# Hybrid attention layer on eight cores: from tile 7 on, the SiLU gate product as two GpSimd operations behind the query norms in place of one VectorE operation

## The chip, the cores and the metric

The kernel runs on all 8 cores of one Trainium2 chip. Each core takes one half of the query tiles of one of the four batches (core c: batch c // 2, and of each pair of 128-row tiles the one of its parity), so all cores do the same amount of work with no exchange between them. The metric is the device time in microseconds of the slowest core. A profile is one execution seen by the hardware profiler on its slowest core; times in it count from the first instruction.

## What is computed

One pre-normalised projection feeds two groups of attention heads, and each group's output is multiplied by its own SiLU gate path before one output projection and the residual:

```python
    h = rms_norm(x, norm_gain)
    proj = jnp.einsum('bsd,dc->bsc', h, w_in)
    (q_n, kc, vc, ks, vs, kw, vw, gate_logits, z_n,
     q_d, k_d, v_d, qi, ki, wi, z_d) = split_columns(proj, IN_WIDTHS)
    ...
    o_nsa = g[..., 0:1] * o_cmp + g[..., 1:2] * o_sel + g[..., 2:3] * o_win
    o_nsa = o_nsa.reshape(B, S, NSA_WIDTH) * jax.nn.silu(z_n)
    ...
    o_dsa = o_dsa.reshape(B, S, DSA_WIDTH) * jax.nn.silu(z_d)
    mixed = jnp.concatenate([o_nsa, o_dsa], axis=-1)
    return x + jnp.einsum('bsc,cd->bsd', mixed, w_out)
```

Group A has a compressed branch ("cmp"), a branch over selected blocks ("sel") and a sliding window ("win"); group B ("dsa") attends to the 256 keys that a small indexer scores highest. The two z parts are 512 columns each. SiLU is written here as silu(z) = (tanh(z/2) + 1) * z/2.

## The kernel before, in words

After a first phase over all keys a core works through 16 query tiles of 128 rows, j = 0 to 15. For each tile TensorE goes through steps of 128 keys, in the order dsa(i), sel(i), cmp(i+1), win(i+1) (list `STEPS`); dsa and sel have 2i+2 steps each, so later tiles are longer. Between the steps TensorE does pieces of other jobs, placed by hand in the table `FILL`: the transposes and projections that prepare tile i+2 ("xT", "qi", "q", "z"), the transposes of the queries, and the output projection "out" of tile i-1, whose eight pieces are spread up to the second last window step. ScalarE takes the exponential of each step from PSUM, reads the finished jobs out (table `READS`), and runs `x_front` (L1046), the sum of squares of the next x tile, at a fixed place: behind the exponential of the second window step (table `X_FRONT`, from tile 7 on).

VectorE goes, for each i, through: `residual(i-2)` (L1438, waits for "out"), the factors and the block selection of tile i, the index scores of tile i+1 (L1172), a bracket, 11 search passes over all scores of the tile (`search_pass`, L1355; the pass itself is L1359, its two small steps are L1169), and the mask `negd` (`mask_keys`, L1366), for which TensorE's dsa steps of the tile wait. The passes grow by 256 columns with each tile.

GpSimd goes, for each i, through: `x_norm(i+2)` (L1527), a wait for VectorE's index scores, `mix_global(i-1)` (L1590) and `mix_local(i)`, then `index_query(i+2)`, `query_gains(i+2)` and two `q_norm(i+2, w)` (L1552), whose last instruction writes `qrd`. All its two-input operations go through one helper and have the line L1525. `ordered` waits for an instruction before the next one is issued.

The SP queue issues the loads in a fixed order: for each i the store of the tile before, its residual rows, two masks, then `load_x2(i+3)` (L591, x rows into `xt`) and `load_cs2(i+3)`.

The gate product: for tiles j < 7 ScalarE writes SiLU(z) of both PSUM banks straight into the gate buffer `Zs`. From tile 7 on (`TANH_FROM`), `read_out_job` writes tanh(z/2) into `zt`, which shares its memory with the normalised x (`xn_b`) and its transpose (`hT_b`), and z/2 into `xt`, the buffer of the x tile:

```python
                if kind == "z" and j >= TANH_FROM:
                    act(zt.rearrange("p (a b) -> p a b", b=512), FF[:], AF.Tanh, scale=0.5)
                    e.wait_ge(g_xn, j + 1)
                    act(xt[:].rearrange("p (a b) -> p a b", b=512), FF[:], AF.Copy, scale=0.5).then_inc(a_F, 1)
```

VectorE's `gate_z(j)` (L1297) makes the product between search passes 8 and 9 of iteration j-2 and counts the semaphore `v_z`. Three places wait for it: `load_x2(j+1)` on the SP queue, since it overwrites `xt`; `x_front(j+1)` on ScalarE, since it overwrites `xn_b`; and `mix_global(j)` on GpSimd, which multiplies by `Zs`.

Of the kernel before, what the change touches and what calls it, by code (L numbers as in the profile page):

```python
# [10 lines left out]
ALU = mybir.AluOpType  # L11
# [5 lines left out]
NQ = 16  # L17
# [57 lines left out]
TANH_FROM = 7  # L75
# [149 lines left out]
READ = {}  # L225
# [11 lines left out]
def build():  # L237
# [29 lines left out]
    with ExitStack() as es:  # L267
        def sbuf(stack, name, shape, dt=F32):
            return stack.enter_context(nc.sbuf_tensor("s_" + name, list(shape), dt))
# [4 lines left out]
        def sem(name):  # L274
            return es.enter_context(nc.semaphore(name))
# [66 lines left out]
        xt = sbuf(es, "xt", [128, 1024])  # L342
# [7 lines left out]
        zt = xh[:].bitcast(F32)  # L350
# [7 lines left out]
        Zs = [sbuf(es, "Zs0", [128, 1024], BF16)]  # L358
# [109 lines left out]
        a_F = sem("a_F")  # L468
# [8 lines left out]
        v_S = sem("v_S")  # L477
        g_half = sem("g_half")
        g_mix = sem("g_mix")
        v_z = sem("v_z")  # L480

        N_CONST = 4 * 16

# [57 lines left out]
        def _(e):  # L541
# [49 lines left out]
            def load_x2(j):  # L591
                if j >= 1:
                    e.wait_ge(g_xn, j)
                    e.wait_ge(d_x2, 16 * j)
                if j > TANH_FROM:
                    e.wait_ge(v_z, j - TANH_FROM)
                e.dma_start(out=xt[:], in_=x_own[j * 128:(j + 1) * 128, :]).then_inc(d_x2, 16)

            def load_cs2(j):
# [348 lines left out]
        def _(e):  # L948
            def act(out, in_, func, **kw):
                return e.activation(out=out, in_=in_, func=func, **kw)  # L950
# [95 lines left out]
            def x_front(j):  # L1046
                e.wait_ge(d_x2, 16 * (j + 1))
                if j >= 1:
                    e.wait_ge(p_F, JOB["xT", j - 1, 0] + 1)
                if j > TANH_FROM:  # L1050
                    e.wait_ge(v_z, j - TANH_FROM)
                act(xn_b, xt[:], AF.Square, accum_out=st_b[:, 0:1]).then_inc(a_x2, 1)

            def read_out_job(key):
# [79 lines left out]
            for t, turn in enumerate(TURNS):  # L1134
                e.wait_ge(p_sc, t + 1)
                if turn[0] == "idx":
                    m, j = PAIR[turn[1:]], turn[1]
# [8 lines left out]
                kind, i, kt = STEPS[s]  # L1146
# [13 lines left out]
        def _(e):  # L1160
# [10 lines left out]
            def stt(out, in0, scalar, in1, op0, op1):  # L1171
                return e.scalar_tensor_tensor(out=out, in0=in0, scalar=scalar, in1=in1, op0=op0, op1=op1)  # L1172
# [121 lines left out]
                e.wait_ge(v_ord, done.n)  # L1294
                e.reciprocal(out=g[:], in_=g[:]).then_inc(v_G, 1)

            def gate_z(j):  # L1297
                e.wait_ge(a_F, READ["z", j, 0])
                e.wait_ge(g_mix, j - 2)
                stt(Zs[j % 3][:], zt, 1.0, xt[:], ALU.add, ALU.mult).then_inc(v_z, 1)  # L1300

            def index_scores(j):

                n = nkeys(j)
                for ch in range(nchunks(j)):
                    w = min(512, n - ch * 512)
                    scs = SC[:, ch * 512:ch * 512 + w]
                    for h in range(4):
                        m = PAIR[j, ch, h // 2]
                        rr = RR[m % 4][:, h % 2, 0:w]  # L1310
                        e.wait_ge(a_exp, TURN[j, ch, h // 2] + 1)
                        if h == 0:
                            ts(scs, rr, wi[j % 2][:, 0:1], None, ALU.mult).then_inc(v_R, 1)
                        else:
                            e.wait_ge(v_R, 2 * m + h % 2)
                            stt(scs, rr, wi[j % 2][:, h:h + 1], scs, ALU.mult, ALU.add).then_inc(v_R, 1)
                e.wait_ge(v_R, 2 * (PAIR[j, nchunks(j) - 1, 1] + 1))
                tt(SC[:, 0:128], SC[:, 0:128], mab[:, 0:128], ALU.add).then_inc(v_S, 1)
                tt(SC[:, n - 128:n], SC[:, n - 128:n], mab[:, 128:256], ALU.add).then_inc(v_S, 1)
# [129 lines left out]
            for i in range(NQ):  # L1449
                if i >= 2:  # L1450
                    residual(i - 2)
                if i >= 1:
                    global_factors(i - 1)
                late = SELECT_LATE_FROM <= i and i + 1 < NQ
                if not late:
                    select(i, SC)
                    local_factors(i)
                if i + 1 < NQ:
                    index_scores(i + 1)
                if late:  # L1460
                    select(i, big)
                    local_factors(i)
                if i + 1 < NQ:
                    bracket(i + 1)
                    for it in range(NIT):
                        search_pass(i + 1, it)
                        if i + 2 < NQ and it == 5:
                            gates(i + 2)
                        if TANH_FROM <= i + 2 < NQ and it == 8:
                            gate_z(i + 2)  # L1470
                    mask_keys(i + 1)
            residual(NQ - 2)
            global_factors(NQ - 1)
# [3 lines left out]
        def _(e):  # L1477
# [42 lines left out]
            def ordered(instruction):  # L1520
                instruction.then_inc(g_ord, done.tick())
                e.wait_ge(g_ord, done.n)

            def tt(out, in0, in1, op):
                return e.tensor_tensor(out=out, in0=in0, in1=in1, op=op)  # L1525
# [26 lines left out]
            def q_norm(j, w):  # L1552

                kb = kq[w]
                e.wait_ge(a_F, READ["q", j, w])
                if j >= 1 or w == 1:
                    e.wait_ge(g_qr, 2 * j + w)
                if j >= 1:
                    e.wait_ge(g_qi, j)
                ordered(tt(ktmp_b[:], kb[:], kb[:], ALU.mult))  # L1560
                n = 32
                while n >= 1:
                    ordered(tt(ktmp_b[:, :, 0:n], ktmp_b[:, :, 0:n], ktmp_b[:, :, n:2 * n], ALU.add))
                    n //= 2
                ordered(e.tensor_scalar(out=qrs[:, w, :], in0=ktmp_b[:, :, 0], scalar1=1.0 / 64.0, scalar2=EPS, op0=ALU.mult, op1=ALU.add))
                tt(qrs[:, w, :], qrs[:, w, :], mhalf[:], ALU.pow)
                swap_halves(kb, ktmp2_b, gcs[:, w, :], 8)
                ordered(tt(ktmp_b[:], kb[:], gcs[:, w, 0:64].unsqueeze(1).to_broadcast([128, 8, 64]), ALU.mult))
                ordered(tt(ktmp_b[:], ktmp_b[:], ktmp2_b[:], ALU.add))
                if w == 1 and j >= 1:  # L1570
                    e.wait_ge(p_F, JOB["qT", j - 1, 1] + 1)
                elif w == 0 and j >= 2:
                    e.wait_ge(p_F, JOB["nsT", j - 2, 0] + 1)
                rotated = qrd[:] if w else QM[j % 2][:, :, 1:3, :]
                tt(rotated.rearrange("p r g d -> p g r d"), ktmp_b[:].rearrange("p (g r) d -> p g r d", g=2),
                   qrs[:, w, :].rearrange("p (g r) -> p g r", g=2).unsqueeze(3).to_broadcast([128, 2, 4, 64]), ALU.mult).then_inc(g_qr, 1)

            def by(c):
                return c.unsqueeze(2).to_broadcast([128, 8, 64])

# [9 lines left out]
            def mix_global(i):  # L1590

                z = Zs[i % 3]
                Os, Od = OH["sel"][0][:, :, 0:64], OH["dsa"][i % 2][:, :, 0:64]
                e.wait_ge(v_cB, i + 1)
                e.wait_ge(a_F, READ["z", i, 0])
                if i >= TANH_FROM:
                    e.wait_ge(v_z, i + 1 - TANH_FROM)
                e.wait_ge(g_A, i + 1)
                if i >= 1:
                    e.wait_ge(p_F, JOB["mxT", i - 1, 0] + 1)  # L1600
                tt(Os, Os, by(cfB[:, 0:8]), ALU.mult)
                ordered(tt(Od, Od, by(cfB[:, 8:16]), ALU.mult))
                tt(Os, Os, cA[:], ALU.add)
                ordered(tt(mixed[:, 512:1024].rearrange("p (h d) -> p h d", d=64), Od, z[:, 512:1024].rearrange("p (h d) -> p h d", d=64), ALU.mult))
                tt(mixed[:, 0:512].rearrange("p (h d) -> p h d", d=64), Os, z[:, 0:512].rearrange("p (h d) -> p h d", d=64),
                   ALU.mult).then_inc(g_mix, 1)
# [16 lines left out]
            for i in range(NQ):  # L1623
                apart = i >= MIX_APART and i + 1 < NQ
                if apart:
                    if i + 2 < NQ:
                        x_norm(i + 2)
                    e.wait_ge(v_S, 2 * (i + 1))
                if i >= 1:
                    mix_global(i - 1)  # L1630
                mix_local(i)
                if i + 2 < NQ:
                    if not apart:
                        x_norm(i + 2)
                    index_query(i + 2)
                    query_gains(i + 2)
                    q_norm(i + 2, 0)
                    q_norm(i + 2, 1)
            mix_global(NQ - 1)
    return nc  # L1640
def _consts(p):
# [105 lines left out]
```

## Time and profile before

| | us |
|---|---|
| median of 3 runs | 1538.53 |
| lowest and highest run | 1537.57, 1538.72 |
| the profiled execution, own time | 1539.54 |
| its span on the slowest core (core 2) | 1538.0 |
| spans of the other cores | 1527.4 to 1534.5 |

In the rows below each line begins with the start and the duration in us, where it is from a timeline or from the chain of waits; then engine (PE is TensorE, DVE VectorE, ACT ScalarE, POOL GpSimd, SPq the SP queue), line, operation, and output <- input by the program's names. A bracket at the end is the idle time of that engine just before, and what ended it. The prefixes s_ and p_ stand for SBUF and PSUM; `xhb` is the memory that `xn_b`, `hT_b` and `zt` share. L1164 to L1175 are VectorE's helpers, L950 is ScalarE's and L664 and L667 are TensorE's.

### The profile page before, as it was taken

Reading aid. Unit: us, or ns where it says so; the run is one execution under the profiler, and the core shown is the slowest. Engines: PE = TensorE matmul, PEld = TensorE weight load, DVE = VectorE, ACT = ScalarE, POOL = GpSimd, SP = SyncE. Lnnn points to the kernel's source line nnn. Section 1 sums busy time; section 2 is a strip of 40 time slices with the busy share of each in tenths; the row PEclk is TensorE's granted clock in tenths of the full one; section 3 lists DMA queues with packets and bytes.
Section 4 is the critical chain, followed back from the end, with each engine's and each line's share of the span. In section 5 each row is a group of like instructions: output and inputs, shape, how many; then the busy total and the mean of one; then the engine's idle time right before and its main releaser. Section 6 shows DMA issues by size and latency. Waiting matters only on the chain.

```text
span 1538.0 us, 35478 instructions; the slowest of 8 cores (1527.4 to 1538.0 us)
## 1 busy us (share of the span) xinstructions
PE 1174.0 (76%) x10724; PEld 607.9 (40%) x10724; DVE 1143.6 (74%) x1895; ACT 1121.5 (73%) x1434; POOL 725.8 (47%) x854
## 2 busy tenths in 40 slices
PE   2767777767677778786878787877878879789695
PEld 1445554423233333342434343443424435335353
DVE  2676665367588888888888898898989989989600
ACT  3777773456576777686878687878878888689584
POOL 2568754778776574653637263451605416020201
PEclk9998888878889999999999898998989999899898
DMA  7677765220011100101010101000010000000001
GB/s 221 163 171 177 183 148 135 58 69 6 15 46 47 47 1 33 45 3 47 2 47 2 46 2 46 2 17 31 2 47 2 17 31 2 31 2 1 29 1 42
DMA packets 37620, 77.54 MB, mean 50 GB/s; under 512 B 6848, under 2 KB 16064, under 8 KB 37056
## 3 DMA queue, kind: packets, MB, share of 16 engines
q1 hardware_dynamic: 37440, 75.27, 17.9%
q8 instruction: 97, 1.59, 0.4%
q14 instruction: 83, 0.68, 0.2%
HBM read 66.87 MB, written 8.39 MB: 49 GB/s over the span
## 4 chain that ended last, share of the span: by engine, by line
DVE 41%; PE 20%; issue 12%; ACT 10%; DMA 8%; POOL 7%; DVEq 1%; SPq 1%; ACTq 0%; POOLq 0%
DVE s_junk L1359 24%; PE p_pp L664 12%; PE p_ff L664 4%; ACT s_ET L950 4%; DVE s_thr L1169 4%; DMA s_wst<-w 3%; PE p_oo L664 2%; DVE s_SC L1172 2%; DVE s_junk L1334 2%; DMA s_wst<-wQ 2%; ACT s_junk L950 2%; ACT s_RR L950 2%; POOL s_ktmpb L1525 2%; DMA s_xta<-x_all 1%; DMA s_wst<-wO 1%
## 5 line engine op out<-in xcount | busy, mean ns | idle before, releaser
L950 ACT ACTIVATE s_ET<-p_pp 128x1024 bf16<-128x1024 f32 x644 | 645.9, 1027 | 155.1 <-PE p_pp L664 138.7
L1359 DVE TENSOR_SCALAR_CACHE_REDUCE s_junk<-s_SC,s_thr 128x512 uint8<-128x512 f32 (+14 forms) x165 | 429.7, 2604 | 18.0 <-DVE s_thr L1169 0.2
L664 PEld LDWEIGHTS p_oo<-s_Vaug,s_ET 128*128 128x128 bf16 x4960 | 233.4, 100 | 181.9 <-issue 74.6
L664 PE MATMUL p_oo<-s_Vaug,s_ET 128*128 128x65 bf16 x4960 | 264.0, 198 | 20.2 <-ACT s_OcmpA L950 8.2
L1525 POOL TENSOR_TENSOR s_OselA<-s_OselA,s_cfB 128x512 f32<-128x512 f32 x16 | 16.7, 1042 | 468.4 <-DVE s_SC L1164 309.5
L664 PE MATMUL p_ff<-s_wQb,s_xhb 128*128 128x512 bf16 (+1 forms) x640 | 165.7, 377 | 33.7 <-ACT s_xhb L950 20.7
L664 PE MATMUL p_pp<-s_QMT,s_KT 128*128 128x512 bf16 x544 | 164.0, 383 | 22.9 <-ACT s_ET L950 14.9
L664 PE MATMUL p_pp<-s_i,s_negd 128*128 128x512 bf16 x544 | 180.1, 415 | 0.0
L664 PE MATMUL p_pp<-s_QdT,s_KT 64*128 64x512 bf16 x544 | 115.4, 416 | 57.0 <-DVE s_negd L1169 32.8
L1169 DVE TENSOR_SCALAR s_thr<-s_thr,s_widths 128x1 f32<-128x1 f32 x330 | 80.4, 244 | 36.6 <-DVE s_thr L1169 0.9
L664 PE MATMUL p_pp<-s_KT,s_QiT 64*128 64x512 bf16 (+1 forms) x284 | 60.1, 412 | 48.3 <-ACT s_ET L950 47.5
L1164 DVE TENSOR_TENSOR s_xr<-p_ff,s_xr 128x512 f32<-128x512 f32 x32 | 21.3, 684 | 101.5 <-PE p_ff L664 101.5
L664 PE MATMUL p_pp<-s_wKb,s_hTa 128*128 128x448 bf16 (+1 forms) x384 | 89.8, 392 | 0.0
L1172 DVE SCALAR_TENSOR_TENSOR s_SC<-s_RR,s_wi,s_SC 128x512 f32<-128x512 bf16 (+1 forms) x108 | 81.2, 752 | 11.3
L664 PE MATMUL p_ff<-s_wOb,s_mixT 128*128 128x512 bf16 x256 | 83.9, 433 | 1.4 <-ACT s_mixT L950 1.4
L1172 DVE SCALAR_TENSOR_TENSOR s_SC<-s_junk,s_wi,s_SC 128x512 f32<-128x512 bf16 (+1 forms) x105 | 76.5, 728 | 11.0
L1525 POOL TENSOR_TENSOR s_ktmpb<-s_ktmpb 128x256 f32<-128x256 f32 (+2 forms) x192 | 70.2, 366 | 27.5
L664 PEld LDWEIGHTS p_ff<-s_wQb,s_xhb 128*128 128x128 bf16 x640 | 52.8, 102 | 63.9 <-issue 43.0
L664 PEld LDWEIGHTS p_pp<-s_QdT,s_KT 64*128 64x128 bf16 x544 | 30.0, 94 | 120.4 <-issue 112.7
L664 PEld LDWEIGHTS p_pp<-s_QMT,s_KT 128*128 128x128 bf16 x544 | 43.5, 97 | 75.7 <-issue 50.8
L1503 POOL TENSOR_TENSOR s_ktmp2a<-s_kbufa,s_csa 128x256 f32<-128x256 f32 x32 | 37.8, 1180 | 74.1 <-DVE s_kbufa L1164 74.1
L950 ACT ACTIVATE s_RR<-p_pp 128x1024 bf16<-128x1024 f32 (+1 forms) x72 | 67.0, 975 | 0.3
(184 smaller groups left out, 2125.1 us busy)
## 6 DMA issues: line engine op xcount, KB each, us to landing
s_xta<-x_all SPq DMA_DIRECT2D x32, 512.0 KB, 5.7
s_wst<-wQ SPq DMA_DIRECT2D x32, 291.5 KB, 5.0
s_wst<-w SPq DMA_DIRECT2D x32, 256.0 KB, 4.3
s_xt<-x_own SPq DMA_DIRECT2D x16, 512.0 KB, 3.6
s_xr<-x_own SPq DMA_DIRECT2D x16, 512.0 KB, 3.6
y<-s_xr SPq DMA_DIRECT2D x16, 512.0 KB, 2.7
s_wst<-wO SPq DMA_DIRECT2D x16, 256.0 KB, 4.1
s_csa<-cs_all SPq DMA_DIRECT2D x32, 64.0 KB, 2.0
```

Source lines behind the costliest of these rows:

```text
L664: return e.matmul(out, lhsT=lhsT, rhs=rhs, start=start, stop=stop, skip_group_check=True)
L950: return e.activation(out=out, in_=in_, func=func, **kw)
L1164: return e.tensor_tensor(out=out, in0=in0, in1=in1, op=op)
L1169: return e.tensor_scalar(out=out, in0=in0, scalar1=s1, scalar2=s2, op0=op0, op1=op1)
L1172: return e.scalar_tensor_tensor(out=out, in0=in0, scalar=scalar, in1=in1, op0=op0, op1=op1)
L1334: e.tensor_reduce(out=gm, in_=SC[:, 0:pairs].rearrange("p (u m c) -> p m u c", m=256, c=2), axis=AX.XY, op=ALU.max).then_inc(v_ord, done.t ...
L1359: e.tensor_scalar(out=junk8[:, 0:n], in0=SC[:, 0:n], scalar1=thr[:, 0:1], scalar2=None, op0=ALU.is_ge, op1=ALU.add, accum_out=thr[:, 1:2]) ...
L1503: e.tensor_tensor(out=ktmp2[:, 0:n, 0:32], in0=kb[:, 0:n, 32:64], in1=sA, op=ALU.mult)
L1525: return e.tensor_tensor(out=out, in0=in0, in1=in1, op=op)
```

## The change

VectorE's `gate_z` is removed. GpSimd gets a `gate_z` of two operations: tanh times z/2, in place in `zt`, and behind a wait the sum of that and z/2, into `Zs`. It stands behind the two query norms of the same tile, and it counts `g_z`, for which the three places wait now. No transfer, no matmul and no ScalarE instruction is changed.

```diff
--- before.py
+++ after.py
@@ -477,7 +477,7 @@
         v_S = sem("v_S")
         g_half = sem("g_half")
         g_mix = sem("g_mix")
-        v_z = sem("v_z")
+        g_z = sem("g_z")
 
         N_CONST = 4 * 16
 
@@ -593,7 +593,7 @@
                     e.wait_ge(g_xn, j)
                     e.wait_ge(d_x2, 16 * j)
                 if j > TANH_FROM:
-                    e.wait_ge(v_z, j - TANH_FROM)
+                    e.wait_ge(g_z, j - TANH_FROM)
                 e.dma_start(out=xt[:], in_=x_own[j * 128:(j + 1) * 128, :]).then_inc(d_x2, 16)
 
             def load_cs2(j):
@@ -1048,7 +1048,7 @@
                 if j >= 1:
                     e.wait_ge(p_F, JOB["xT", j - 1, 0] + 1)
                 if j > TANH_FROM:
-                    e.wait_ge(v_z, j - TANH_FROM)
+                    e.wait_ge(g_z, j - TANH_FROM)
                 act(xn_b, xt[:], AF.Square, accum_out=st_b[:, 0:1]).then_inc(a_x2, 1)
 
             def read_out_job(key):
@@ -1294,11 +1294,6 @@
                 e.wait_ge(v_ord, done.n)
                 e.reciprocal(out=g[:], in_=g[:]).then_inc(v_G, 1)
 
-            def gate_z(j):
-                e.wait_ge(a_F, READ["z", j, 0])
-                e.wait_ge(g_mix, j - 2)
-                stt(Zs[j % 3][:], zt, 1.0, xt[:], ALU.add, ALU.mult).then_inc(v_z, 1)
-
             def index_scores(j):
 
                 n = nkeys(j)
@@ -1466,8 +1461,6 @@
                         search_pass(i + 1, it)
                         if i + 2 < NQ and it == 5:
                             gates(i + 2)
-                        if TANH_FROM <= i + 2 < NQ and it == 8:
-                            gate_z(i + 2)
                     mask_keys(i + 1)
             residual(NQ - 2)
             global_factors(NQ - 1)
@@ -1575,6 +1568,12 @@
                 tt(rotated.rearrange("p r g d -> p g r d"), ktmp_b[:].rearrange("p (g r) d -> p g r d", g=2),
                    qrs[:, w, :].rearrange("p (g r) -> p g r", g=2).unsqueeze(3).to_broadcast([128, 2, 4, 64]), ALU.mult).then_inc(g_qr, 1)
 
+            def gate_z(j):
+
+                e.wait_ge(a_F, READ["z", j, 0])
+                ordered(tt(zt, zt, xt[:], ALU.mult))
+                tt(Zs[j % 3][:], zt, xt[:], ALU.add).then_inc(g_z, 1)
+
             def by(c):
                 return c.unsqueeze(2).to_broadcast([128, 8, 64])
 
@@ -1594,7 +1593,7 @@
                 e.wait_ge(v_cB, i + 1)
                 e.wait_ge(a_F, READ["z", i, 0])
                 if i >= TANH_FROM:
-                    e.wait_ge(v_z, i + 1 - TANH_FROM)
+                    e.wait_ge(g_z, i + 1 - TANH_FROM)
                 e.wait_ge(g_A, i + 1)
                 if i >= 1:
                     e.wait_ge(p_F, JOB["mxT", i - 1, 0] + 1)
@@ -1636,6 +1635,8 @@
                     query_gains(i + 2)
                     q_norm(i + 2, 0)
                     q_norm(i + 2, 1)
+                    if i + 2 >= TANH_FROM:
+                        gate_z(i + 2)
             mix_global(NQ - 1)
     return nc
 def _consts(p):
```

## Rows read from the trace of the kernel before

**Rows 1.** The page's chain that ended last, shares by engine
```profile
DVE 41%; PE 20%; issue 12%; ACT 10%; DMA 8%; POOL 7%; DVEq 1%; SPq 1%; ACTq 0%; POOLq 0%
```

**Rows 2.** The chain of waits in order of time, tiles 7 to 9
```profile
634.18 1.33 DVE s_Zs L1172
635.58 3.44 DMA s_xt<-x_own
...
783.83 1.43 DVE s_negd L1169
```

**Rows 3.** The product on VectorE: its tile view, and VectorE's timeline in tile 12
```profile
L1172 DVE SCALAR_TENSOR_TENSOR s_Zs<-s_xhb,s_xt x9: 1214/1216/1586, 634.2 to 1318.8; 128x1024 bf16<-128x1024 f32 x9
...
1019.26 0.60 DVE L1169 TENSOR_SCALAR s_thr<-s_thr,s_widths 128x1 f32<-128x1 f32 x2
1019.98 3.41 DVE L1359 TENSOR_SCALAR_CACHE_REDUCE s_junk<-s_SC,s_thr 128x3072 uint8<-128x3072 f32 x1
...
1023.51 0.60 DVE L1169 TENSOR_SCALAR s_thr<-s_thr,s_widths 128x1 f32<-128x1 f32 x2
...
1025.15 3.41 DVE L1359 TENSOR_SCALAR_CACHE_REDUCE s_junk<-s_SC,s_thr 128x3072 uint8<-128x3072 f32 x1
```

**Rows 4.** GpSimd's costs: groups by shape (busy us, mean ns), and x_norm's minimum/median/maximum
```profile
L1525 POOL TENSOR_TENSOR s_ktmpb<-s_ktmpb,s_ktmp2b 128x512 f32<-128x512 f32 x22 | 28.3, 1287 | 3.4 <-POOL s_ktmpb L1525 0.4
L1525 POOL TENSOR_TENSOR s_ktmpb<-s_kq 128x512 f32<-128x512 f32 x22 | 22.9, 1040 | 35.8 <-ACT s_kq L950 33.2 <-POOL s_QM L1525 2.3 <-POOL s_gcs L1525 0.3
L1525 POOL TENSOR_TENSOR s_ktmpb<-s_ktmpb 128x256 f32<-128x256 f32 x22 | 15.9, 725 | 3.2
...
L1532 POOL TENSOR_SCALAR s_xhb<-s_xt,s_st1b x8: 2851/3345/4462, 641.7 to 1225.0; 128x1024 bf16<-128x1024 f32 x8
```

**Rows 5.** Timeline around the product of tile 7
```profile
634.38 2.25 POOL L1525 TENSOR_TENSOR s_ktmpb<-s_kq,s_gcs 128x512 f32<-128x512 f32 x1
...
638.24 1.04 POOL L1525 TENSOR_TENSOR s_qrd<-s_ktmpb,s_qrs 128x512 bf16<-128x512 f32 x1 [0.20 <-POOL s_ktmpb L1525]
...
639.21 1.06 ACT L950 ACTIVATE s_xhb<-s_xt 128x1024 bf16<-128x1024 f32 x1 [4.01 <-DMA s_xt<-x_own]
...
644.44 0.61 PE L664 MATMUL p_pp<-s_QdT,s_KT 64*128 64x512 bf16 x2
```

**Rows 6.** Timeline around the product of tile 8
```profile
702.43 1.04 POOL L1525 TENSOR_TENSOR s_qrd<-s_ktmpb,s_qrs 128x512 bf16<-128x512 f32 x1 [0.20 <-POOL s_ktmpb L1525]
...
708.48 1.06 ACT L950 ACTIVATE s_xhb<-s_xt 128x1024 bf16<-128x1024 f32 x1 [4.10 <-DMA s_xt<-x_own]
```

**Rows 7.** Timeline around the product of tile 9
```profile
775.12 1.85 POOL L1525 TENSOR_TENSOR s_qrd<-s_ktmpb,s_qrs 128x512 bf16<-128x512 f32 x1 [0.20 <-POOL s_ktmpb L1525]
...
779.80 1.06 ACT L950 ACTIVATE s_xhb<-s_xt 128x1024 bf16<-128x1024 f32 x1 [2.16 <-DMA s_xt<-x_own]
...
782.53 3.61 POOL L1532 TENSOR_SCALAR s_xhb<-s_xt,s_st1b 128x1024 bf16<-128x1024 f32 x1 [0.18 <-POOL s_st1b L1525]
...
785.65 0.61 PE L664 MATMUL p_pp<-s_QdT,s_KT 64*128 64x512 bf16 x2 [0.87 <-DVE s_negd L1169]
```

**Rows 8.** Timeline around the product of tile 10
```profile
849.53 1.04 POOL L1525 TENSOR_TENSOR s_qrd<-s_ktmpb,s_qrs 128x512 bf16<-128x512 f32 x1 [0.20 <-POOL s_ktmpb L1525]
...
857.18 1.06 ACT L950 ACTIVATE s_xhb<-s_xt 128x1024 bf16<-128x1024 f32 x1 [2.15 <-DMA s_xt<-x_own]
...
862.96 0.61 PE L664 MATMUL p_pp<-s_QdT,s_KT 64*128 64x512 bf16 x2 [1.75 <-DVE s_negd L1169]
```

**Rows 9.** Timeline around the product of tile 11
```profile
931.35 1.04 POOL L1525 TENSOR_TENSOR s_qrd<-s_ktmpb,s_qrs 128x512 bf16<-128x512 f32 x1 [0.20 <-POOL s_ktmpb L1525]
...
941.17 1.06 ACT L950 ACTIVATE s_xhb<-s_xt 128x1024 bf16<-128x1024 f32 x1 [1.40 <-DMA s_xt<-x_own]
...
943.61 2.85 POOL L1532 TENSOR_SCALAR s_xhb<-s_xt,s_st1b 128x1024 bf16<-128x1024 f32 x1 [0.18 <-POOL s_st1b L1525]
...
945.40 2.53 DVE L1169 TENSOR_SCALAR s_negd<-s_SC,s_thr 128x2816 bf16<-128x2816 f32 x1 [0.18 <-DVE s_thr L1164]
```

## The prediction

> **What bounds the kernel now.** I read three views in this order. First the page's shares of the chain that ended last [rows 1]: VectorE carries 41% of it, GpSimd 7%. So VectorE time is worth something, and GpSimd has room on average; but an average says nothing of the stage in which the edit lands. Second, the chain of waits in order of time, from tile 7 on [rows 2]. In the stage of tile 7 the chain does not stay on VectorE: it goes through the gate product itself (634.18), then through the load of the next x tile into `xt` (635.58, 3.44 us), and from there to ScalarE's `x_front(8)`. The stage of tile 8 has the same three steps, two stages in all. From tile 9 on the chain passes from the last search pass to the mask (783.83 in tile 9) and on to TensorE. So the product has two values: its VectorE time, and its end, which releases `xt`. Third, the timelines around each product, for what GpSimd does at that time [rows 5 to 9]. I call "stage j" the iteration that makes tile j's product.
>
> **What VectorE gives back.** Nine products of 1.22 us median are removed [rows 3]. What counts is the distance from the last small step of a pass to the next pass: 1023.51 to 1025.15, 1.64 us, with the product between; 1019.26 to 1019.98, 0.72 us, without. So 0.92 us a tile, 8.3 us over nine, if nothing else ends later.
>
> **What GpSimd takes on.** Each tile costs two two-input operations over 128x1024 with a wait between. No row has this shape. Between 256 and 512 columns a sum of two different operands grows from 0.725 to 1.287 us [rows 4], 2.2 ns a column, which gives 2.41 us for 1024; two of them and the 0.20 us that such a wait shows [rows 5] make 5.0 us. Lower bound: the square of one operand takes 1.040 us at 512 [rows 4], so 1.23 ns a column and 1.67 us; two and the wait, 3.5 us. Upper bound: `x_norm`'s single operation over 128x1024 takes 2.85 us at least and 4.46 us at most [rows 4]: 5.9 us, or 9.1 us if VectorE holds each of them up. I take 5.0, since the sum of two different operands is the nearest row. The Trainium skill, page "GPSIMD Engine Reference", section "Performance versus the Vector engine", gives 4497 ns for a two-input sum of 2048 columns and advises VectorE for such work; half of that is an estimate of 2.25 us, so 4.7 us a tile, by which the time below would be about 1 us less; the trace's 1.287 us for 512 columns lies a little above a quarter of that figure, 1.12.
>
> **What moves on the path.** The new product stands behind both `q_norm`s on GpSimd, whose last instruction writes `qrd`. When it ends, the SP queue may issue `load_x2`, ahead of `load_cs2` on that queue, and only then can ScalarE run `x_front`. Behind `x_front` on ScalarE stand the exponentials of the window steps, TensorE waits for those, and the second half of `out` stands behind them on TensorE; VectorE's `residual` waits for it. GpSimd's next work, `x_norm`, waits for `x_front` anyway. From the product's end to `x_front` it is 3.7 us (635.51 to 639.21) [rows 2, 5]; I take the same after GpSimd. No DMA is added.
>
> Stage 7: `qrd` ends at 639.28, but an operation before it took 2.25 us beside VectorE's product (634.38), where a sum of that size takes 1.29; without the product it ends at about 638.3 [rows 4, 5]. Add 5.0 for the product, 0.5 for VectorE's mask that falls into it (bounds 0 and 1), and 3.7: `x_front` at 647.5 in place of 639.21. That is 8.3 us, and nothing hides it: TensorE starts the first global step at 644.44 without a wait for the mask [rows 5], so everything behind `x_front` shifts.
>
> Stage 8: `qrd` ends at 703.47; plus 8.7 is 712.2, against 708.48: 3.7 us, again on the chain [rows 6].
>
> Stage 9: `qrd` took 1.85 us beside the product; at the 1.04 of its other rows it ends at 776.16, so `x_front` at 784.9 against 779.80, 5.1 us. Here TensorE waited 0.87 us for the mask (785.65), which absorbs as much: 4.2 us [rows 5, 7].
>
> Stage 10: 850.57 plus 8.7 is 859.3, against 857.18: 2.1 us. TensorE waited 1.75 us for the mask (862.96), so 0.3 us is left [rows 8].
>
> Stage 11: 932.39 plus 8.7 is 941.1, against 941.17 [rows 9]: even. From here on the 11 passes have outgrown the query norms, and the new product is hidden under passes; if it cost 9 us, that cover would be gone in stage 11 too. So VectorE's 0.92 us shows in stages 11 to 15. In stages 11 to 13 there may be more: the mask over 2816 columns took 2.53 us, having started 1.8 us after `x_norm` (943.61, 945.40) [rows 9]; the mask over 2304 columns in stage 9 took 1.43 us, having started 1.3 us after `x_norm`, and there GpSimd's operation took 3.61 us instead [rows 2, 7]. At 1.43 for 2304, 2816 columns should cost 1.75: 0.8 us is lost to the meeting. A mask 0.92 us earlier meets `x_norm` as in stage 9. I count half of it: 1.3 us for each of the three, with 0 and 1.7 as bounds. Stages 14 and 15: 0.9 each. Together 5.7 us back.
>
> The Trainium skill, page "SBUF — State Buffer", section "Who interferes with whom", says that of two such instructions the one that starts second fully blocks until the first is done. By that the mask in stages 11 to 13 would end with `x_norm` as before, some 3.9 us of gain would be missing, and the time would be about 1553 us. Stage 9's rows speak against it, since the mask came second and was not held.
>
> **The sum.** 8.3 + 3.7 + 4.2 + 0.3 - 5.7 = 10.8 us slower. The profiled execution took 1539.54 us (span 1538.0 on its slowest core), so it would take 1550.3. It lies 1.0 us above the median of the runs, 1538.53; against that median I forecast **1549.3 us**.
>
> **Rivals.**
> *Absorbed, faster.* The place is the stretch between `x_front` and `residual` in stages 7 to 9. If ScalarE and TensorE catch up there before VectorE needs them, or the product costs so little that `x_front` is not later than 639.21 in stage 7, only the nine times 0.92 us are left: 1538.5 - 8.3 = 1530.2 us. For it: VectorE has the largest share of the chain [rows 1]. Against it: `qrd` alone ends after the old product's end in stage 7 (638.3 against 635.5), so no price above zero can save that stage, and the chain goes through `xt` there [rows 2]. Chance 0.08.
> *Only stage 7 counts, no change.* If the delays of stages 8 to 10 are made up, it is 8.3 - 8 x 0.92, 0.9 us slower: about 1539.5 us. Against it: the same three chain steps in stage 8. Chance 0.07.
> *Dear on GpSimd.* Each operation costs 4.46 us, as the slowest `x_norm` [rows 4], 9.1 us a tile. Then stages 7 to 10 lose 11.9, 7.8, 8.3 and 4.5 us, stage 11 about 1, and the last four give 4 back: some 30 us, 1568 us. For it: VectorE and GpSimd do hold each other up [rows 5, 7, 9]. Against it: the query norms run beside the same passes, and their sums keep 1.29 us on average [rows 4]. Chance 0.06.
>
> **How the numbers follow.** The forecast case has 0.79. With the price at 3.5 us its stages give 6.8, 2.2, 2.7 and -0.9, less 5.7: 5.1 us, 1543.6. With 5.9 us and no gain in stages 11 to 13 they give 9.2, 4.6, 5.1 and 1.2, less 1.8: 18.3 us, 1556.8. A little room on either side makes the range 1543 to 1558 us; it leaves out the three rivals, which together have 0.21, and nearly nothing of the forecast. A measurement of this kernel can tell about 0.2%, 3.1 us, from no change. Slower by more: 0.79 + 0.06 = 0.85. Within: 0.07. Faster by more: 0.08.
>
> **What would show it.** In the profile of the changed kernel: two GpSimd operations of about 2.4 us behind each `qrd` from tile 7 on; ScalarE's idle time before `x_front` put down to the `xt` load at some 12 us in stage 7, 8 in stage 8, 7 in stage 9, 4 in stage 10, 1 or 2 in stage 11 and none later; VectorE waiting for `out` before the second `residual` half some 8 us longer in stage 7; passes of unchanged length with none of the products between; masks of stages 11 to 13 under 2 us. The chain should go from GpSimd's product through the load in stages 7 to 9. The forecast is wrong if ScalarE's wait is there and VectorE's next passes start no later, if the operations cost well under 1.7 or over 3 us, or if later stages lose time as well.

## The result and the profile after

The changed kernel takes 1553.12 us (median of four runs, 1550.56 to 1559.16) against 1538.05 us before (a fourth run was added to the three of the table above): a ratio of 1.0107, interval 1.0075 to 1.0139. Timed once more among the experiments it took 1550.69 us, ratio 1.0104, 1.0087 to 1.0122. The forecast was 1549.3 us with 1543 to 1558 as its range, or 10.8 us slower; the medians lie 15.1 us apart, and 15.0 the second time. The profiled execution took 1550.56 us, the fastest of the four and 11.0 more than the profiled one before; its slowest core is core 3 (span 1549.0), core 2, of which the rows of before are, has 1548.5.

The shares of the chain that ended last, in the page after, answer to [rows 1]:

```profile
DVE 32%; PE 21%; POOL 14%; issue 12%; ACT 12%; DMA 7%; DVEq 1%; SPq 1%; ACTq 0%; POOLq 0%
```

VectorE's share fell from 41% to 32%, and GpSimd's doubled. GpSimd's group of the two new operations, by shape (busy us, mean ns, then idle time before and what ended it), on core 2:

```profile
L1518 POOL TENSOR_TENSOR s_xhb<-s_xhb,s_xt 128x1024 f32<-128x1024 f32 x9 | 21.2, 2354 | 4.7 <-ACT s_xt L950 4.7
L1518 POOL TENSOR_TENSOR s_Zs<-s_xhb,s_xt 128x1024 bf16<-128x1024 f32 x9 | 21.2, 2352 | 1.3
```

With 0.15 us between the two that is 4.86 us a tile. The 4.7 us of idle time are two waits for ScalarE's read-out of z, ahead of the products of tiles 14 and 15, where no `x_front` waits for the load.

Next the timeline of core 2 in stage 7 and at the same places of stages 8 to 11. These rows answer to [rows 5 to 9].

```profile
637.59 1.04 POOL L1518 TENSOR_TENSOR s_qrd<-s_ktmpb,s_qrs 128x512 bf16<-128x512 f32 x1 [0.20 <-POOL s_ktmpb L1518]
638.59 2.34 POOL L1518 TENSOR_TENSOR s_xhb<-s_xhb,s_xt 128x1024 f32<-128x1024 f32 x1
641.07 2.34 POOL L1518 TENSOR_TENSOR s_Zs<-s_xhb,s_xt 128x1024 bf16<-128x1024 f32 x1
641.12 3.24 DVE L1169 TENSOR_SCALAR s_negd<-s_SC,s_thr 128x1792 bf16<-128x1792 f32 x1 [0.17 <-DVE s_thr L1164]
...
647.27 1.06 ACT L950 ACTIVATE s_xhb<-s_xt 128x1024 bf16<-128x1024 f32 x1 [11.74 <-DMA s_xt<-x_own]
...
654.69 0.69 DVE L1164 TENSOR_TENSOR s_xr<-p_ff,s_xr 128x512 f32<-128x512 f32 x1 [9.73 <-PE p_ff L664]
...
721.14 1.06 ACT L950 ACTIVATE s_xhb<-s_xt 128x1024 bf16<-128x1024 f32 x1 [9.35 <-DMA s_xt<-x_own]
...
798.02 1.06 ACT L950 ACTIVATE s_xhb<-s_xt 128x1024 bf16<-128x1024 f32 x1 [7.09 <-DMA s_xt<-x_own]
...
876.64 1.06 ACT L950 ACTIVATE s_xhb<-s_xt 128x1024 bf16<-128x1024 f32 x1 [4.21 <-DMA s_xt<-x_own]
...
959.99 1.06 ACT L950 ACTIVATE s_xhb<-s_xt 128x1024 bf16<-128x1024 f32 x1 [1.27 <-DMA s_xt<-x_own]
...
962.43 3.87 POOL L1525 TENSOR_SCALAR s_xhb<-s_xt,s_st1b 128x1024 bf16<-128x1024 f32 x1 [0.18 <-POOL s_st1b L1518]
...
963.73 1.69 DVE L1169 TENSOR_SCALAR s_negd<-s_SC,s_thr 128x2816 bf16<-128x2816 f32 x1 [0.18 <-DVE s_thr L1164]
```

The reader is to see one path: the query norm's last instruction, the two operations, then 3.9 us to `x_front`, which ScalarE has awaited for 11.74 us (4.01 before). VectorE waits 9.73 us for `out` before its second `residual` half. From stage 7 to 11 ScalarE's wait shrinks: 11.74, 9.35, 7.09, 4.21, 1.27; from then on there is none. The last two lines are GpSimd's `x_norm` and VectorE's mask in stage 11. The chain of waits after, in order of time, says the same; the lines are of the first two stages (start, us, what):

```profile
637.59 1.04 POOL s_qrd L1518
638.63 2.31 POOL s_xhb L1518
641.07 2.35 POOL s_Zs L1518
643.49 3.59 DMA s_xt<-x_own
...
711.14 1.04 POOL s_qrd L1518
712.17 2.33 POOL s_xhb L1518
714.64 2.35 POOL s_Zs L1518
717.06 3.89 DMA s_xt<-x_own
```

In [rows 2] this piece began with VectorE's product; now everything of both query norms ahead of it is on the chain too.

**Where the time went.** I cut each profiled execution at the first instruction of the bracket (VectorE's reduction over the scores) of each tile; the distance from tile j-1's to tile j's is stage j. The table gives medians over the eight cores, in us; the last column but one adds up stages 11 to 15, the last is what follows. The rows from the fourth on belong to the experiments below.

| kernel | 7 | 8 | 9 | 10 | 11 to 15 | tail |
|---|---|---|---|---|---|---|
| before | 66.4 | 70.4 | 73.4 | 76.7 | 475.6 | 169.2 |
| after | 73.9 | 75.8 | 78.5 | 79.2 | 466.8 | 168.8 |
| after, once more | 73.9 | 75.7 | 78.5 | 79.9 | 469.4 | 169.3 |
| GpSimd for tiles 7 to 10 only | 74.0 | 75.6 | 78.4 | 78.8 | 472.1 | 168.5 |
| GpSimd from tile 11 only | 66.5 | 71.1 | 74.5 | 76.6 | 465.4 | 169.6 |
| GpSimd for tile 7 only | 73.9 | 71.1 | 75.2 | 77.9 | 471.9 | 168.5 |
| VectorE, behind the last pass | 72.9 | 76.8 | 79.6 | 78.5 | 476.5 | 169.1 |
| before, two operations beside | 66.9 | 70.9 | 73.6 | 80.4 | 475.0 | 167.8 |
| after, own room | 67.2 | 68.0 | 75.7 | 79.0 | 463.8 | 167.2 |
| before, own room | 66.8 | 70.8 | 72.8 | 79.7 | 472.7 | 167.8 |
| after, late x_front | 68.2 | 70.8 | 75.9 | 79.7 | 468.8 | 169.3 |
| before, late x_front | 66.8 | 73.6 | 76.3 | 80.3 | 472.3 | 168.1 |
| after, inside the norm | 69.5 | 68.8 | 75.2 | 79.5 | 466.5 | 169.4 |

Stages 7 to 10 lose 20.5 us; stages 11 to 15 give 8.8 back, 6.2 in the second profile. In the profile "VectorE, behind the last pass" cores 4 to 7 ran at a lower clock than the others (0.85 against 0.91 to 0.93), but the medians of cores 0 to 3 alone are the same in stages 7 to 9 to 0.1 us.

### The profile page after: what moved, and what is told of

Same layout as the page of the kernel before. It is cut to its first block, busy times and chain, and to the rows that moved or that the text cites. A ratio compares the mean times of both kernels' runs of the same rounds, so it can differ in the third digit from the quotient of the medians.

```text
span 1549.0 us, 35487 instructions; the slowest of 8 cores (1537.1 to 1549.0 us)
## 1 busy us (share of the span) xinstructions
PE 1172.0 (76%) x10724; PEld 604.3 (39%) x10724; DVE 1131.9 (73%) x1886; ACT 1121.6 (72%) x1434; POOL 765.2 (49%) x872
## 4 chain that ended last, share of the span: by engine, by line
DVE 32%; PE 21%; POOL 14%; issue 12%; ACT 12%; DMA 7%; DVEq 1%; SPq 1%; ACTq 0%; POOLq 0%
DVE s_junk L1354 18%; PE p_pp L664 13%; ACT s_ET L950 5%; POOL s_ktmpb L1518 5%; PE p_ff L664 4%; DVE s_thr L1169 3%; PE p_oo L664 3%; DMA s_wst<-wQ 2%; ACT s_junk L950 2%; DVE s_SC L1172 2%; ACT s_RR L950 2%; DVE s_junk L1329 2%; POOL s_ktmp2a L1497 1%; DMA s_xta<-x_all 1%; POOL s_qrs L1518 1%
## 5 line engine op out<-in xcount | busy, mean ns | idle before, releaser
L664 PE MATMUL p_ff<-s_wQb,s_xhb 128*128 128x512 bf16 (+1 forms) x640 | 162.6, 371 | 34.1 <-ACT s_xhb L950 20.7
L1164 DVE TENSOR_TENSOR s_xr<-p_ff,s_xr 128x512 f32<-128x512 f32 x32 | 21.4, 685 | 120.1 <-PE p_ff L664 120.1
L664 PE MATMUL p_pp<-s_wKb,s_hTa 128*128 128x448 bf16 (+1 forms) x384 | 93.2, 403 | 0.0
L1172 DVE SCALAR_TENSOR_TENSOR s_SC<-s_junk,s_wi,s_SC 128x512 f32<-128x512 bf16 (+1 forms) x105 | 76.5, 728 | 12.0 <-DVE s_SC L1168 0.9
L1518 POOL TENSOR_TENSOR s_ktmpb<-s_ktmpb 128x256 f32<-128x256 f32 (+2 forms) x192 | 70.8, 369 | 27.8 <-POOL s_ktmpb L1518 0.4
L950 ACT ACTIVATE s_RR<-p_pp 128x1024 bf16<-128x1024 f32 (+1 forms) x72 | 67.2, 975 | 0.3
```

Source lines behind the costliest of these rows:

```text
L664: return e.matmul(out, lhsT=lhsT, rhs=rhs, start=start, stop=stop, skip_group_check=True)
```

## The experiments

My theory was **late release**: the loss is the later end of the product, which holds the load of `xt` and with it `x_front`. The rival was **contention**: two long GpSimd operations hold up VectorE wherever they run. Each ratio is against runs of the kernel before on the same chip; their medians in the three sets were 1535.02, 1536.16 and 1535.67 us.

**1. Two halves of the change.** The product on GpSimd from tile 11 on, on VectorE up to 10; then the reverse, with `range(7, 11)`.

```diff
+ON_GPSIMD = range(11, 16)
...
-                        if TANH_FROM <= i + 2 < NQ and it == 8:
+                        if TANH_FROM <= i + 2 < NQ and i + 2 not in ON_GPSIMD and it == 8:
...
+                    if i + 2 in ON_GPSIMD:
+                        gate_z(i + 2)
```

> The product is made by VectorE up to tile 10 and by GpSimd from tile 11 on. Late release: no x_front is later than before, five times 0.9 us and some more where the mask no longer meets x_norm: 4.5 to 8.5 us faster than the kernel before, 1530 to 1534 us. Contention: GpSimd's work costs in each of five tiles, so no gain or slower, 1538 us or more.

Measured: 1531.42 us, ratio 0.9968 (0.9952 to 0.9983), that is 2.6 to 7.4 us faster.

> The product on GpSimd for tiles 7 to 10 alone, on VectorE between passes 8 and 9 from tile 11 on. The kernel before and the changed kernel differ by +7.5, +5.4, +5.1 and +2.5 us in stages 7 to 10 (medians over the cores) and by -0.4, -1.3, -2.2, +0.1 and -5.0 us in stages 11 to 15. Late release, with the give-back in the later stages: +16 to +21 us against the kernel before, with ScalarE's waits for the x load as in the changed kernel (about 11.7, 9.4, 7.1 and 4.2 us). If the later stages give nothing back, so that the move from tile 11 on is worth nothing by itself: about +11 us, as the whole change.

Measured: 1552.98 us, ratio 1.0115 (1.01 to 1.0129), 17.7 us slower, with stages 7 to 10 as in the changed kernel. So the change is a loss and a gain added up. The cut between tile 10 and tile 11 is where the prediction put the turn of the sign; by the stages' medians it lies there (stage 10 longer by 2.5 and 3.2 us in the two profiles, stage 11 by -0.4 and 0.4). The table shows the gain apart: in the six profiles with GpSimd's product from tile 11 on, stages 11 to 15 take 463.8 to 469.4 us, mean 466.8; in the seven with VectorE's, 471.9 to 476.5, mean 473.7. That is 6.9 us; the prediction had 5.7.

**2. The release alone, without GpSimd.** The kernel before, with the product of tiles 7 to 9 on VectorE behind the last pass.

```diff
-                        if TANH_FROM <= i + 2 < NQ and it == 8:
+                        if TANH_FROM <= i + 2 < NQ and it == (10 if i + 2 < 10 else 8):
```

> The kernel before with the product of tiles 7 to 9 on VectorE behind the last search pass in place of behind the ninth, so that it ends some 5.4, 6.1 and 6.9 us later, and GpSimd does nothing more than before. Late release: x_front later by these amounts, ScalarE's waits for the x load about 9.5, 10 and 9 us, and the stages of tiles 7 to 9 together 15 to 20 us longer. The rival, that GpSimd's work beside VectorE and TensorE's clock made the loss: 0 to +4 us.

Measured: 1555.75 us, ratio 1.0143 (1.0108 to 1.0178), 22 us slower. Timeline of core 2 in stage 7, the product and `x_front`:

```profile
637.24 1.22 DVE L1172 SCALAR_TENSOR_TENSOR s_Zs<-s_xhb,s_xt 128x1024 bf16<-128x1024 f32 x1
...
642.03 1.06 ACT L950 ACTIVATE s_xhb<-s_xt 128x1024 bf16<-128x1024 f32 x1 [9.63 <-DMA s_xt<-x_own]
```

ScalarE's wait for the load grows as after the change, and stages 7 to 9 lose 6.5, 6.4 and 6.2 us, though GpSimd does nothing new. The time of the release makes the loss by itself.

**3. GpSimd's work alone, without the release.** The kernel before, with two GpSimd operations of the same size behind the query norms of tiles 7 to 10, on data that nobody waits for.

```diff
+            def product_beside(j):
+                e.wait_ge(a_F, READ["z", j, 0])
+                ordered(tt(spare, wo32[:, 0:1024], wo32[:, 1024:2048], ALU.mult))
+                ordered(tt(spare, spare, wo32[:, 0:1024], ALU.add))
...
+                    if TANH_FROM <= i + 2 < 11:
+                        product_beside(i + 2)
```

> The kernel before, with VectorE's product kept, and two GpSimd operations of the same size behind the query norms of tiles 7 to 10 on data that nobody waits for (weights read as f32, written into an unused part of SC). Late release: the operations alone cost nothing, 0 to 2 us, 1538 to 1540 us. Contention: they cost what the change lost in these stages, 10 to 19 us, 1548 to 1557 us.

Measured: 1542.82 us, ratio 1.0051 (1.0031 to 1.0071), 7.8 us slower. Both theories missed. Core 2, stage 7:

```profile
644.87 1.06 ACT L953 ACTIVATE s_xhb<-s_xt 128x1024 bf16<-128x1024 f32 x1 [3.91 <-DMA s_xt<-x_own]
...
647.59 2.35 POOL L1528 TENSOR_TENSOR s_SC<-s_SC,s_wOb 128x1024 f32<-128x1024 f32 x1
647.64 3.25 DVE L1172 TENSOR_SCALAR s_negd<-s_SC,s_thr 128x1792 bf16<-128x1792 f32 x1 [0.18 <-DVE s_thr L1167]
```

`x_front` waits as before (3.91), and stages 7 to 9 stay within 0.5 us of before. Part of the work does cost: the mask takes 3.25 us in place of 1.15, where it begins 0.05 us behind GpSimd's second operation; but in stage 7 this lost 0.5. What the kernel lost lies in stage 10, 3.7 us by the medians. Core 2 there, GpSimd's first operation and VectorE's own product, which this kernel keeps:

```profile
856.29 2.35 POOL L1528 TENSOR_TENSOR s_SC<-s_wOb 128x1024 f32<-128x1024 f32 x1
...
857.05 2.67 DVE L1175 SCALAR_TENSOR_TENSOR s_Zs<-s_xhb,s_xt 128x1024 bf16<-128x1024 f32 x1
```

VectorE's product begins 0.76 us behind GpSimd's operation and takes 2.67 us in place of 1.22 (2.64 to 2.67 on six cores, 1.78 on two), and the mask behind it comes 50.7 us after the stage's start in place of 49.2 (medians). The changed kernel cannot have this meeting, since it has no product on VectorE. So this experiment was not GpSimd's work alone, and its 7.8 us are no measure of what that work costs in the changed kernel. The rest of the 3.7 us is not shown; stage 10 also swings with TensorE's clock (below).

**4. The wait taken away.** Tanh and z/2 of tiles 7 to 10 as bf16 in a part of the score buffer that is unused up to then, so that the load of `xt` and `x_front` wait for no product: first on the changed kernel, then on the kernel before.

```diff
+        OWN_ROOM = range(TANH_FROM, 11)
+        tanh_own = SC[:, 3072:3584].bitcast(BF16)
+        half_own = SC[:, 3584:4096].bitcast(BF16)
...
-                if j > TANH_FROM:
+                if j > TANH_FROM and j - 1 not in OWN_ROOM:
...
-                    act(zt.rearrange("p (a b) -> p a b", b=512), FF[:], AF.Tanh, scale=0.5)
+                    act(tanh.rearrange("p (a b) -> p a b", b=512), FF[:], AF.Tanh, scale=0.5)
```

> As the changed kernel, but in tiles 7 to 10 tanh and z/2 go as bf16 into a part of SC that is not yet in use, so neither the x load nor x_front waits for the product. Late release (my theory): stages 7 to 10, which lost 18.6 us on core 2, lose nothing, and VectorE's 0.9 us a tile shows in all nine stages: about 1530 us, 8 us below the kernel before; ScalarE's idle time before x_front put down to the xt load is 0 in these stages. Contention (rival): GpSimd's two operations stand where they stood, so the time stays near 1550 us.

Measured: 1526.63 us, ratio 0.9949 (0.9932 to 0.9967), 8.4 us faster than before and the fastest of all kernels here.

> Tanh and z/2 of tiles 7 to 10 as bf16 in memory of their own, as in the earlier experiment, but the product stays on VectorE between passes 8 and 9. The load and x_front of these tiles wait for no product. Late release as the only reason of the change's loss: the waits of 4.0, 4.1, 2.2 and 2.2 us go and the kernel is 3 to 8 us faster than before; the GpSimd version with the same room was 8.4 us faster, so what VectorE's nine products cost by themselves is the distance between the two, by the slot of 0.92 us at most 8 us. If GpSimd's presence had cost time in stages 7 to 10 this kernel would be the faster one of the two.

Measured: 1535.76 us, ratio 1.0002 (0.9977 to 1.0027): no gain, where I expected 3 to 8 us. Stage 7 of core 2, `x_front`, the mask and TensorE's first use of it, in this kernel:

```profile
634.23 1.07 ACT L958 ACTIVATE s_xhb<-s_xt 128x1024 bf16<-128x1024 f32 x1
...
640.87 1.15 DVE L1180 TENSOR_SCALAR s_negd<-s_SC,s_thr 128x1792 bf16<-128x1792 f32 x1 [0.17 <-DVE s_thr L1175]
...
642.38 0.61 PE L672 MATMUL p_pp<-s_QdT,s_KT 64*128 64x512 bf16 x2 [3.90 <-DVE s_negd L1180]
```

`x_front` waits for nothing and comes 4.1 us earlier in its stage (634.23 less 599.73, against 639.21 less 600.62 before); now TensorE waits 3.90 us for the mask. TensorE's first use of the mask comes only 1.2 us earlier in its stage (642.38 less 599.73, against 644.44 less 600.62 before). So in the kernel before, load and mask ended almost together: [rows 2] show the load on the chain, but VectorE's passes stood right behind it. And the 1.2 us are lost again behind the longer wait: over stage 7 the granted clock of TensorE on core 2 is 0.87 in place of 0.95, and the stage takes 66.8 us in place of 66.4. An earlier release is worth nothing there, a later one costs in full. The distance between the two kernels of this experiment, some 8 us, comes with the work taken off VectorE; by the table it lies in stages 11 to 15 (463.8 against 472.7).

**5. x_front put later.** `x_front` of the tiles up to 11 behind the second dsa step instead of behind the second window step: first on the changed kernel, then on the kernel before.

```diff
-FRONT_EARLY_FROM = 5
+FRONT_EARLY_FROM = 10
```

> As the changed kernel, but x_front of the tiles up to 11 stands behind the second dsa step instead of the second window step, some 8 us later in ScalarE's order. Late release: the x tile has nearly landed when ScalarE comes to it, so the wait falls from 11.7, 9.4, 7.1 and 4.2 us to some 3, 1, 0 and 0 us; 1530 to 1537 us. Contention: the place of x_front changes nothing, about 1552 us.

Measured: 1539.76 us, ratio 1.0034 (1.0017 to 1.0051). No `x_front` up to tile 11 waits for the load any more, and about two thirds of the loss are gone, but the kernel stays 4.7 us slower than before; I had expected less. The other one was to tell why:

> The kernel before with x_front of the tiles up to 11 behind the second dsa step, as in the earlier experiment, but with the product on VectorE. In that experiment the waits for the x load were gone and the time was still 4.7 us above the kernel before. If the late x_front itself costs that (x_norm and the next tile's preparation start later): +3 to +8 us here too. If the product on GpSimd costs it by running beside VectorE's work: 0 to -8 us here, since the two waits of 4 us in stages 7 and 8 go as well.

Measured: 1545.56 us, ratio 1.0066 (1.005 to 1.0083), 9.4 us slower. Core 2, stage 7:

```profile
649.44 1.05 ACT L950 ACTIVATE s_xhb<-s_xt 128x1024 bf16<-128x1024 f32 x1
...
651.87 2.85 POOL L1532 TENSOR_SCALAR s_xhb<-s_xt,s_st1b 128x1024 bf16<-128x1024 f32 x1 [0.18 <-POOL s_st1b L1525]
```

`x_front` comes 11.2 us later in its stage than in [rows 5] (649.44 less 599.61, against 639.21 less 600.62), GpSimd's `x_norm` behind it too, and stages 8 to 10 lose 3.2, 2.9 and 3.6 us. The late `x_front` costs by itself. With it in place GpSimd's product is no loss: 9.4 us over the kernel before without it, 4.7 with it.

**6. One tile.** The product on GpSimd for tile 7 alone (`ON_GPSIMD = range(7, 8)` in the first experiment's diff).

> The product on GpSimd for tile 7 alone, all others on VectorE as before. Late release, each late x_front paid in its own stage: x_front of tile 8 some 7.5 us later, stage 7 +7.5 us as in the changed kernel (the prediction's first term was 8.3), the other stages as before, the whole +6 to +9 us. If a later stage makes up for it, since VectorE's passes and not the release set the pace there: 0 to +4 us.

Measured: 1548.18 us, ratio 1.009 (1.0073 to 1.0106), 12.5 us slower, more than expected. Stage 7 loses 7.5 us in its median, as the theory has it. The profiled execution took 1543.41 us, the fastest of the six and only 7.7 above the median of before, so most of what is above 7.5 is in no trace, and its cause stays open. What the trace shows is how far the cores of one execution differ: stage 9 takes 73.0 us on core 2 and 76.5 on core 0. Two stretches of stage 9 around the mask, on core 0 and then on core 2 (stretch, its us, busy us and instructions of PE, PEld, DVE, ACT and POOL, then the granted clock of TensorE, the DMA share and GB/s):

```profile
790.00:800.00 10.00, 7.67 (x51) 2.94 (x49) 6.03 (x12) 5.03 (x7) 3.08 (x1) 0.66 0.14 55
800.00:810.00 10.00, 8.81 (x64) 3.41 (x64) 8.16 (x24) 7.59 (x9) 0.00 (x0) 0.66 0.19 62
...
785.00:795.00 10.00, 6.31 (x50) 2.74 (x52) 7.18 (x14) 7.03 (x9) 4.36 (x3) 0.83 0.12 48
795.00:805.00 10.00, 8.38 (x65) 3.26 (x65) 8.79 (x25) 8.28 (x10) 0.00 (x0) 0.83 0.23 69
```

TensorE has the lower of its two clocks (1.2 and 2.4 GHz) for part of these stretches: more of it on core 0 (mean 0.66) than on core 2 (0.83), with the same program. Over the whole stage the mean is 0.90 and 0.95.

**7. The same work, released earlier.** The changed kernel with the two operations moved into the second query norm, ahead of its last five operations.

```diff
                 tt(qrs[:, w, :], qrs[:, w, :], mhalf[:], ALU.pow)
+                if w == 1 and j >= TANH_FROM:
+                    gate_z(j)
...
                     q_norm(i + 2, 1)
-                    if i + 2 >= TANH_FROM:
-                        gate_z(i + 2)
```

> The changed kernel with the same two GpSimd operations moved inside the second query norm, behind its pow and ahead of its last five operations, which take some 5.2 us with their waits; TensorE needs qrd only some 28 us later. The release comes some 5 us earlier than in the changed kernel, GpSimd's work is the same. Late release: x_front about 5 us earlier in stages 7 to 9 than in the changed kernel, those stages +2.5, +0.5 and 0 to +1 us against the kernel before, stages 11 to 15 as in the changed kernel; the whole 12 to 18 us under the changed kernel and 0 to 6 us under the kernel before. If GpSimd's added work beside VectorE costs by itself, as the experiment with the two operations beside suggests (+7.8 us): +3 to +10 us against the kernel before.

Measured: 1534.41 us, ratio 0.9986 (0.9969 to 1.0002): 16.3 us under the changed kernel's 1550.69 in the same set. Core 2, stage 7:

```profile
633.00 2.35 POOL L1518 TENSOR_TENSOR s_Zs<-s_xhb,s_xt 128x1024 bf16<-128x1024 f32 x1
...
639.24 1.06 ACT L950 ACTIVATE s_xhb<-s_xt 128x1024 bf16<-128x1024 f32 x1 [6.59 <-DMA s_xt<-x_own]
...
639.54 1.65 POOL L1518 TENSOR_TENSOR s_qrd<-s_ktmpb,s_qrs 128x512 bf16<-128x512 f32 x1 [0.20 <-POOL s_ktmpb L1518]
```

GpSimd does exactly the work of the change, only five small operations change places with it, and the kernel is as fast as the one before: stages 7 to 10 lose 6.1 us in place of 20.5, and stages 11 to 15 give 9.1 back. Of the 6.1 us, 3.1 lie in stage 7, where `x_front` still comes 2.6 us later than before, and 2.8 in stage 10, where it waits for nothing. By this and the second experiment contention is not the cause of the loss.

**8. The changed kernel once more**, beside the last two.

> The changed kernel once more, to have its time beside the same runs of the kernel before as the two other kernels of this set. The four runs so far lie between 1550.6 and 1559.2 us. By its profile stages 7 to 10 lose 20 us and stages 11 to 15 give 9 back: +11 us against the kernel before; by the medians of the first runs +15 us. Either way +10 to +18 us.

Measured: 1550.69 us, ratio 1.0104 (1.0087 to 1.0122).

## Why the prediction was right, and where its steps were not

**The price on GpSimd.** Forecast 5.0 us, measured 4.86: the operation of 1024 columns took 2.35 us, 2.41 was worked out from the 256 and 512 columns of [rows 4]. The Trainium skill, "GPSIMD Engine Reference", section "Performance versus the Vector engine", has 4497 ns for 2048 columns; half of that is an estimate of 2.25 us, 0.10 below what the trace shows. The lower bound of 3.5 us was poorly founded: its 1.23 ns a column came from the square at 512 columns and a sum at 256, two kinds of operation.

**The waits of ScalarE.** Forecast 12, 8, 7, 4 and 1 to 2 us in stages 7 to 11; measured 11.74, 9.35, 7.09, 4.21 and 1.27. The chain in stages 7 to 9 goes as forecast, from GpSimd's product through the load. VectorE's wait for `out` in stage 7 grew by 6.4 us (3.36 to 9.73) and not by 8: `out` came 7.7 us later in the stage, and the mask, drawn out by 2.1 us, ended 1.3 us later.

**The stages.** By the medians of the two profiles stage 7 lost 7.5 us (forecast 8.3), stage 8 5.4 (3.7), stage 9 5.1 (4.2), stage 10 2.5 and 3.2 (0.3). Stage 8 was sized too small. I added the price to the time at which `qrd` ended before; but counted from the stage's start `qrd` ended 0.7 us later than before (712.17 less 674.85, against 703.47 less 666.84), since GpSimd's first query norm waited 1.33 us instead of 0.48 for ScalarE's read-out of the queries, and from the product's end to `x_front` it was 4.2 us instead of 3.7. The step that failed is stage 10: I let TensorE's wait for the mask, 1.75 us [rows 8], absorb all but 0.3 us of the delay. Two things show in its place. The delay did reach VectorE: its second `residual` half, which waited for nothing before, waits 1.8 to 2.3 us for `out` on the eight cores. And TensorE's clock differs. The whole of stage 10, as in the sixth experiment: core 1 before, core 2 before, core 1 after, and core 2 of the changed kernel with own room:

```profile
809.08:885.66 76.58, 60.77 (x596) 30.14 (x595) 68.47 (x109) 64.11 (x75) 36.24 (x44) 1.00 0.08 24
811.40:891.26 79.86, 64.29 (x593) 30.70 (x592) 68.91 (x109) 63.89 (x75) 36.21 (x44) 0.91 0.07 23
825.69:904.93 79.24, 62.26 (x583) 30.22 (x581) 67.51 (x107) 63.33 (x74) 40.63 (x46) 0.96 0.08 23
811.82:890.75 78.93, 64.18 (x586) 30.36 (x583) 67.60 (x107) 63.58 (x74) 39.46 (x46) 0.91 0.05 17
```

Before, five cores kept the full clock and took 76.5 to 76.8 us; the other three, at 0.91 to 0.96, took 77.4 to 79.9, and core 2, on which alone I looked, was the slowest of them. After, all eight have 0.91 to 0.96 and take 78.3 to 81.1 us. Core 2 lost 1.2 us, the median core twice as much. In both kernels with own room `x_front` waits for nothing, and yet stage 10 takes 79.0 and 79.7 us. So the late release is not all of the 2.5 to 3.2 us; how much of it is the clock's, the runs do not separate.

**The give-back.** Forecast 5.7 us in stages 11 to 15; between the two groups of profiles it is 6.9. Its shape was wrong: in the first pair of profiles stages 11 to 13 gave 0.4, 1.3 and 2.2, stage 14 nothing, stage 15 5.0; between the means of the two groups it is 0.4, 2.0, 2.0, -0.5 and 3.0. On core 2 the masks of stages 11 to 13 fell from 2.53, 2.64 and 2.59 us to 1.69, 2.10 and 1.95, where the forecast was under 2. In stage 15 the mask begins 2.9 us sooner after the stage's start, from the product (0.9), from a bracket that met less of GpSimd's work (first reduction to first pass 8.66 us instead of 9.99) and from a `gates` step of 0.20 us instead of 0.91. The last two belong to that profile: four of the seven with VectorE's product have 103.6 to 104.6 us in stage 15, not 106.3.

**The sum.** It came out near the measured one with luck: stages 7 to 10 lost 4.0 us more than forecast (20.5 against 16.5), and stages 11 to 15 gave 3.1 more back (8.8 against 5.7). That fits the 11.0 us between the two profiled executions. The runs lie further apart: the interval of the ratio is 11.5 to 21.4 us, and the 10.8 of the forecast is just below it.

**The meeting of mask and GpSimd.** For stage 7 I took 0.5 us on GpSimd's side. It went the other way: the mask was held until the sum was done (3.24 us where it takes 1.15), and GpSimd kept its 2.34. For stages 11 to 13 I had weighed the Trainium skill, "SBUF — State Buffer", section "Who interferes with whom", against stage 9: the second to start blocks. In this trace the rule holds for the new operation in stage 7, as the mask began 0.05 us behind it. It does not hold for `x_norm` in stage 11 after, which started 1.3 us ahead of the mask: there the mask took 1.69 us and `x_norm` was drawn out to 3.87.

**The reading of the chain.** I gave the end of the old product a value because the chain went through it. The fourth experiment shows that this value is one-sided: ending it earlier was worth nothing, since the mask was right behind. The sum was not touched, as the change moved it the other way. The rival "absorbed" is refuted by the result and the second experiment, "dear on GpSimd" by the price. "Only stage 7 counts" is refuted by stages 8 and 9.

## What to carry to other kernels

Before work moves to an idle engine, look at who waits for its end: here 4.86 us on an engine that is 47% busy cost up to 7.5 us a stage, since the end released a buffer, and with the same work five small operations earlier the kernel was as fast as before. A step on the chain tells what a delay costs, not what a gain is worth; take the wait away in a trial to see what stands behind it. Where stages grow, find the stage in which the sign turns: the late half of this change is a gain, and with room of its own for the early half it beats both kernels, 1526.63 us.

## What the runs showed of the hardware

The mask, VectorE's instruction with one large input, when it begins just behind a two-input operation of GpSimd, waits until that is done: 3.24, 3.02 and 3.25 us in three kernels instead of 1.15. VectorE's gate product, with two large inputs, took 2.67 us instead of 1.22 where it began 0.76 us behind one (third experiment). With bf16 in place of f32 inputs GpSimd's sum over 128x1024 takes 2.11 us, not half. On core 2, the second of the three kernels (after, own room, stage 7):

```profile
640.85 2.11 POOL L1529 TENSOR_TENSOR s_Zs<-s_SC 128x1024 bf16<-128x1024 bf16 x1
640.90 3.02 DVE L1180 TENSOR_SCALAR s_negd<-s_SC,s_thr 128x1792 bf16<-128x1792 f32 x1 [0.17 <-DVE s_thr L1175]
...
644.27 0.61 PE L672 MATMUL p_pp<-s_QdT,s_KT 64*128 64x512 bf16 x2 [4.66 <-DVE s_negd L1180]
```

TensorE's clock is another term of some 3 us a stage, and it differs between cores of one execution: stage 10 before took 76.6 us on core 1 at 1.00 and 79.9 on core 2 at 0.91. Since the slowest core counts, a change of one stage shows in the whole time as itself plus or minus this. What decides which core gets which I can't say from these runs.
